# Layer 0's out-projection in plain fp32 products instead of three products of high and low parts, in a two-layer decoder kernel

**Profiler page.** The page is one execution under the profiler, slowest core; times in us unless marked ns, Lnnn a source line. Parts: engine busy times, 40 slices in busy tenths (PEclk is TensorE's granted clock), DMA queues, the critical chain, the costliest instruction groups (busy, mean ns, idle before and its releaser), DMA issues.

```text
span 1278.0 us, 15820 instructions
## 1 busy us (share of the span) xinstructions
PE 1165.4 (91%) x5608; PEld 925.3 (72%) x5608; DVE 935.6 (73%) x1133; ACT 727.1 (57%) x854; POOL 50.7 (4%) x68
## 2 busy tenths in 40 slices
PE   6977999999889986899999999999899899899893
PEld 5954778888677745788788788788677677677672
DVE  4557565444426436998988898988898998998995
ACT  3346244444113415676776677676777776777671
POOL 0136000000002200000000000000000000000000
PEclk8988999999979896999999999999999999999998
DMA  9450235666341221597897977978989999899880
GB/s 354 163 231 34 85 132 233 247 249 249 133 197 57 109 100 51 222 424 302 349 379 307 397 330 305 425 298 323 414 350 392 415 371 391 358 427 387 362 335 35
DMA packets 43950, 348.95 MB, mean 273 GB/s; under 512 B 5264, under 2 KB 11760, under 8 KB 18416
## 3 DMA queue, kind: packets, MB, share of 16 engines
q1 hardware_dynamic: 38592, 334.93, 64.7%
q10 hardware_dynamic: 5296, 13.24, 2.9%
HBM read 347.08 MB, written 1.07 MB: 272 GB/s over the span
## 4 chain that ended last, share of the span: by engine, by line
PE 68%; DVE 14%; ACT 8%; issue 5%; DMA 4%; DVEq 0%; ACTq 0%; POOL 0%; SPq 0%
PE ps L1636 15%; PE ps L1638 14%; PE ps L1637 14%; DVE gu_lo L1036 7%; PE ps L1617 6%; ACT moe_up_hi L658 4%; PE ps L1873 3%; PE ps L1874 3%; DMA dn<-in_l_exp_down 2%; PE ps L2040 2%; DMA W<-in_l_w_out 2%; DVE W L1525 1%; ACT W L696 1%; PE ps L1883 1%; PE ps L2064 1%
## 5 line engine op out<-in xcount | busy, mean ns | idle before, releaser
L1036 DVE TENSOR_TENSOR gu_lo<-gu,moe_up_hi 128x2048 fp32r<-128x2048 f32 x176 | 402.6, 2288 | 48.2 <-ACT moe_up_hi L658 47.5
L658 ACT CAST moe_up_hi<-gu 128x2048 fp32r<-128x2048 f32 x176 | 336.2, 1911 | 0.0
L1036 DVE TENSOR_TENSOR dn_lo<-dn,moe_dn_hi 128x2048 fp32r<-128x2048 f32 (+1 forms) x88 | 177.6, 2019 | 10.1 <-ACT moe_dn_hi L658 10.1
L1873 PE MATMUL ps<-moe_up_hi,xg_hi 128*128 128x512 f32 x352 | 151.4, 430 | 24.0 <-DVE gu_lo L1036 24.0
L658 ACT CAST moe_dn_hi<-dn 128x2048 fp32r<-128x2048 f32 (+1 forms) x88 | 149.9, 1704 | 10.9 <-PE ps L1638 7.3
L1636 PE MATMUL ps<-moe_up_hi,xg_hi 128*128 128x512 f32 x352 | 140.0, 398 | 9.8 <-DVE gu_lo L1036 7.6
L1637 PE MATMUL ps<-gu_lo,xg_hi 128*128 128x512 f32 x352 | 138.0, 392 | 0.0
L1638 PE MATMUL ps<-moe_up_hi,xg_lo 128*128 128x512 f32 x352 | 137.9, 392 | 0.0
L1874 PE MATMUL ps<-gu_lo,xg_hi 128*128 128x512 f32 x352 | 137.9, 392 | 0.0
L658 ACT CAST hT_hi<-ps 128x256 fp32r<-128x256 f32 x66 | 24.6, 373 | 189.3 <-PE ps L2031 98.4
L1873 PEld LDWEIGHTS ps<-moe_up_hi,xg_hi 128*128 128x128 f32 x352 | 66.1, 188 | 61.3 <-DVE gu_lo L1036 42.9
(11 more groups left out here) (277 smaller groups left out, 2037.2 us busy)
## 6 DMA issues: line engine op xcount, KB each, us to landing
gu<-in_l_exp_gate_up SPq DMA_DIRECT2D x88, 2048.0 KB, 12.7
dn<-in_l_exp_down SPq DMA_DIRECT2D x88, 1024.0 KB, 12.4
gu<-in_l_ffn_gate_up SPq DMA_DIRECT2D x11, 2048.0 KB, 9.3
dn<-in_l_ffn_down SPq DMA_DIRECT2D x11, 1024.0 KB, 4.7
W<-in_l_w_out ACTq DMA_DIRECT2D x2, 4096.0 KB, 17.6
W<-in_l_w_in SPq DMA_DIRECT2D x4, 1608.0 KB, 13.8
W<-in_l_w_cols SPq DMA_DIRECT2D x5, 1024.0 KB, 13.0
gu<-in_l_cmpk_w SPq DMA_DIRECT2D x1, 2048.0 KB, 18.8
```

What stands on the lines that cost most here:

```text
L658: return nc.scalar.copy(dst, src)
L1036: return v.tensor_tensor(dst, src, hi.bitcast(F32), ALU.subtract)
L1873: mm(dst, x_both(k), high[h][:, k % 4 * HALF:(k % 4 + 1) * HALF], start=(k == 0), stop=False)
```

**Timings so far.**

| what | value |
|---|---|
| time, median of 3 runs | 1279.21 us (1277.52 to 1279.73) |
| the profiled execution's own time | 1279.75 us |
| its span in the profile | 1278.0 us |
| TensorE busy | 1165.4 us, 91% |
| VectorE busy | 935.6 us, 73% |
| ScalarE busy | 727.1 us, 57% |
| GpSimd busy | 50.7 us, 4% |
| mean granted TensorE clock | 0.964 of full speed |

**Task.**

```python
def even_layer(x, rel_bias, w_in, ..., w_out, ln1_g, ln1_b, ffn_gate, ffn_up, ffn_down, ln2_g, ln2_b):
    ...
    out_a = banded_gqa(...)
    out_b = nsa_attention(...)
    mix = jnp.concatenate([out_a.reshape(Bn, S, A_Q), out_b.reshape(Bn, S, B_Q)], axis=-1)
    x = layer_norm(ALPHA * x + mix @ w_out, ln1_g, ln1_b)
    return layer_norm(ALPHA * x + swiglu(x, ffn_gate, ffn_up, ffn_down), ln2_g, ln2_b)
```

**Modification.** The high and low parts of `w_out` and of the mix are no longer made. ScalarE copies each summed group to SBUF as plain fp32 (`mix_turn0`), the out-projection multiplies fp32 by fp32, one `matmul` call per chunk in place of three, and the wait for the load of `w_out` moves from ScalarE's pipeline (step 4) to the out-projection on TensorE.

```diff
@@ gpsimd
-                if 4 <= i < 4 + WO_P:
-                    k = i - 4
-                    pool.wait_ge(wo_hi_made, k + 1)
-                    nc.gpsimd.tensor_tensor(w_out_lo[:, k, :], w_out[:, k, :], w_out_hi[:, k, :].bitcast(F32),
-                                            ALU.subtract).then_inc(wo_lo_p, 1)
@@ scalar
-            def mix_hi0(i):
+            def mix_turn0(i):
                 chunks, tok = group_place(i)
                 act.wait_ge(at[0]["o"], i + 1)
-                copy(xTh[:, chunks, tok], ps[6][:, 0:S].rearrange("p (j q) -> p j q", j=2)).then_inc(mix_hi_made, 1)
+                copy(xT[:, chunks, tok], ps[6][:, 0:S].rearrange("p (j q) -> p j q", j=2)).then_inc(mix_turned, 1)
...
-                if 4 <= i < 4 + KD:
-                    if i == 4:
-                        act.wait_ge(ld_wout, 16)
-                    copy(w_out_hi[:, i - 4, :], w_out[:, i - 4, :]).then_inc(wo_hi_made, 1)
@@ vector
-            def mix_lo0(i):
-                chunks, tok = group_place(i)
-                dve.wait_ge(mix_hi_made, group_of(i) + 1)
-                low(mixT_lo[:, chunks, tok], ps[6][:, 0:S].rearrange("p (j q) -> p j q", j=2), xTh[:, chunks, tok])\
-                    .then_inc(mix_lo_made, 1)
...
-                if i >= SUM and closes_group(i - SUM):
-                    mix_lo0(i - SUM)
...
-                if 5 + WO_P <= i < 5 + KD:
-                    k = i - 5
-                    dve.wait_ge(wo_hi_made, k + 1)
-                    low(w_out_lo[:, k, :], w_out[:, k, :], w_out_hi[:, k, :]).then_inc(wo_lo_v, 1)
@@ tensor, values0
                 if group_of(i) and kind != "W":
-                    pe.wait_ge(mix_lo_made, group_of(i))
+                    pe.wait_ge(mix_turned, group_of(i))
@@ tensor, out_proj0
-                pe.wait_ge(mix_lo_made, 8 if tt else 6)
+                pe.wait_ge(mix_turned, 8 if tt else 6)
+                pe.wait_ge(ld_wout, 16)
                 if tt == 0 and half:
                     pe.wait_ge(at[0]["biased"], 4 * N0)
                 for k in range(first, first + n):
-                    if tt == 0 and half == 0:
-                        pe.wait_ge(wo_lo_p if k < WO_P else wo_lo_v, k % WO_P + 1)
-                    last = three(ps[OUT0_BANK[2 * tt + half]][:, :], xTh[:, k, tok], mixT_lo[:, k, tok],
-                                 w_out_hi[:, k, cols], w_out_lo[:, k, cols], k == 0, k == KD - 1)
+                    last = mm(ps[OUT0_BANK[2 * tt + half]][:, :], xT[:, k, tok], w_out[:, k, cols],
+                              start=(k == 0), stop=(k == KD - 1))
```

More of the change, by code:

```diff
@@ L258, in build @@
         x0_lo = part("x0_lo", "gu0", 0, KD * S)[:, :].rearrange("p (k s) -> p k s", k=KD)
-        w_out_hi = part("w_out_hi", "gu2", 0, KD * D)[:, :].rearrange("p (k c) -> p k c", c=D)
-        w_out_lo = part("w_out_lo", "W", 0, KD * D)[:, :].rearrange("p (k c) -> p k c", c=D)
-        mixT_lo = part("mixT_lo", "dn1", 0, KD * S)[:, :].rearrange("p (k s) -> p k s", k=KD)
         w_in1 = W[:, 0:KD * W1_COLS].rearrange("p (k c) -> p k c", c=W1_COLS)
@@ L308, in build @@
         blk_made, cmp_pe, cmp_v, cmp_a = sem("blk_made"), sem("cmp_pe"), sem("cmp_v"), sem("cmp_a")
-        mix_hi_made, mix_lo_made = sem("mix_hi_made"), sem("mix_lo_made")
-        wo_hi_made, wo_lo_p, wo_lo_v = sem("wo_hi_made"), sem("wo_lo_p"), sem("wo_lo_v")
+        mix_turned = sem("mix_turned")
         gates_exp, gates_made = sem("gates_exp"), sem("gates_made")
@@ L377, in build @@
         N0, TURN, SUM = len(units0), 3, 4
-        WO_P = KD // 2
         def group_of(i):
@@ L770, in _ @@
                 if i >= SUM and closes_group(i - SUM):
-                    mix_hi0(i - SUM)
+                    mix_turn0(i - SUM)
                 if i == 2:
@@ L1847, in _ @@
                 if i >= N0:
-                    out_proj0(0, (i - N0) // 2, (i - N0) % 2 * WO_P, WO_P)
+                    out_proj0(0, (i - N0) // 2, (i - N0) % 2 * KD // 2, KD // 2)
             out_proj0(1, 0, 0, KD)
```

**Predicted.** Layer 0's attention pipeline was taken as bound by ScalarE's wait for w_out, not TensorE's work; -8 + 2.7 - 1.3 + 0.1 = -6.5 us gave 1272.7 us, range 1268.5 to 1277.5 us.

**Effect.** The kernel now needs 0.69% less time.

The changed kernel takes 1269.96 us (median of 4 runs, 1269.23 to 1271.22) against 1279.4 us for the kernel before on the same chip: the ratio is 0.9931, with a 95% interval of 0.9918 to 0.9943, or 8.8 us less by the ratio. The profiled execution's span is 1267.5 us (1278.0 us before). The direction and the range were right; the gain is larger than the 6.5 us that were forecast. The profiled execution of the changed kernel (1269.23 us) is the fastest of its four, so the two traces lie 10.5 us apart where the medians lie 9.4 us apart.

The account below looks back on a forecast made before the run.

Parts of the forecast that it names:

- The sum: Whole change: -8 + 2.7 - 1.3 + 0.1 = -6.5 us, passed on to the end by the feed-forward's TensorE chain.
- The wait for the weights: Step 4 of layer 0's attention pipeline: ScalarE idles 6.0 us for the w_out load; an estimated 4.6 us is recovered.
- The lighter engines: Layer 0 up to 123 us: lighter VectorE, ScalarE and GpSimd give about 3.5 us more; most removed work hides.
- The added time of TensorE: Layer 0's out-projection: an fp32 block takes 6.88 us against 5.5 us; 1.35 us more each, 5.4 us for four.
- the two blocks laid between the last steps: First two out-projection blocks, between the last pipeline steps: their added TensorE time costs 2.7 us in full.
- The fourth block: Last out-projection block: cost about 6.7 us at a partly low clock, should cost 6.9 us at the full one.
- The norm: Layer norm behind the second block: started late behind VectorE's feed-forward low parts; with these moved ahead, 1.3 us gained.
- the third block: Out-projection block beside the layer norm: its 6.9 us on TensorE sets the time there, where transposes came 8.1 us later.
- GpSimd: Low parts of the weights on GpSimd: removed work, most of it hidden behind other engines; no separate size given.

**Why the prediction was right, and what it missed.**

The changed kernel takes 0.9931 of the time before, 8.8 us less. The main cause is the side work that making high and low parts laid on ScalarE, VectorE and GpSimd inside the attention pipeline. With all of that side work in place, fp32 products and no wait for the weights, the kernel took 0.9997 of the time before: 8.4 us of side work. Put back alone in the changed kernel, the low parts of the mix cost 5.4 us, ScalarE's eight casts 2.6 us and VectorE's four subtractions 1.2 us (the last within its uncertainty); these sum to 9.2 us, where the three together measured 8.6 us.

**The sum: right in total, wrong in its parts.** The prediction set 8 us of gain (4.6 us from the wait, 3.5 us from lighter engines) against 1.5 us of net loss in and behind the out-projection. In the two traces 10.8 us are gained ahead of its first product, and 1.5 us are lost from there to the transposes (25.5 us before, 27.0 us now). By the runs, the wait and the side work together are worth 10.4 us (1.0012 with both on fp32 products, against 0.9931). So the miss of 2.3 us lies in the gain, and its two parts were wrong in opposite ways: the runs give 1.9 us for the wait and 8.4 us for the engines. That the total came as close as 2.3 us is in part luck.

**The wait for the weights: the step that was mis-sized.** The prediction took the 6.0 us for which ScalarE stood for the load of `w_out` as the largest item and counted 4.6 us of it as recovered. The trace seems to bear that out, as VectorE's next step of the compressed branch starts 4.0 us earlier than before. But the wait put back alone in the changed kernel (1271.55 us) costs 1.7 us, give or take 2.6 us, and taken alone out of a kernel with fp32 products and all side work it is worth 1.9 us, give or take 1.8 us. In the kernel before, the stall reached VectorE through the low part of the mix, for which VectorE stood 5.94 us behind ScalarE. That hand-off does not explain the small price, as the wait is worth about the same with it (1.9 us) and without it (1.7 us). What the traces show is that the stall ran beside slow work of TensorE: with the wait alone put back, ScalarE got going at 91.01 us, but the 16 products that VectorE's step needs took 3.62 us at a granted clock of 0.50 and ended at 92.40 us, and VectorE idled 3.92 us for them. In the kernel with only VectorE's four subtractions put back, where ScalarE waits for no load, VectorE idled 3.92 us there as well. That this covers the whole of the difference to 4.6 us is not shown.

**The lighter engines: mis-sized the other way.** The prediction gave 3.5 us to less work on VectorE, ScalarE and GpSimd, where the runs gave 8.4 us, and listed the low parts of the mix at 0.42 us each, most of it as hidden. It left out the wait in front of them. With them alone put back (1275.06 us), VectorE waits seven times for ScalarE's copy, 7.1 us in all, and everything behind it in VectorE's fixed order, the compressed branch and the next unit's bias, waits too. TensorE idled 0.92 us for one such product, was busy for 2.35 of 4 us, and the next 4 us ran at a granted clock of 0.50, the lower of its two levels (1.2 GHz), where the changed kernel had 1.00; eight score records take 2.03 us there instead of 1.09 us. That the wait and not the bare work of 0.42 us makes the price is read from this trace; no run parts the two.

**The added time of TensorE: right.** Four chunks take 3.63 us instead of 2.95 us, as the 0.17 us a chunk read from layer 1's fp32 projection had said. The prediction had 2.7 us for the two blocks laid between the last steps; the part of them ahead of the last sums cost 2.0 us, and 0.7 us fell behind them. With only the products exchanged and everything else as before, the kernel took 1.0012 (1.0001 to 1.0023) of the time before, 1.5 us more, while the four blocks together are 5.4 us longer on TensorE (32 chunks at 0.17 us). The fourth block was to cost 0.1 us more; it took 6.92 us before (149.88 to 156.80 us) and takes 6.87 us.

**The norm: right in mechanism, nearly in size.** The prediction said that VectorE's low parts of the feed-forward weights would leave the path, and that the third block would run where TensorE had idled. They ended at 142.8 us before, 5.2 us behind the last sums, and end at 128.0 us now, before the last sums are done:

```profile
123.47 4.49 DVE L1021 TENSOR_TENSOR gu_lo<-gu,ffn_up_hi 128x2048 fp32r<-128x2048 f32 x2
```

From the end of the second block to the transposes it was 8.2 us and is 7.05 us, 1.15 us less where 1.3 us were forecast.

**GpSimd: counted as hidden, and partly so.** Alone in the changed kernel, GpSimd's four subtractions cost 4.0 us; on top of the other side work they cost nothing measurable (0.9997 with them, 0.9998 without), and out of the kernel before they are worth 1.5 us. They do delay VectorE: before the change, one product of 128x16 numbers took 1608 ns and ended within 0.05 us of GpSimd's subtraction; without that neighbour it takes 175 ns.

```profile
103.34 2.34 POOL L584 TENSOR_TENSOR w_out_lo<-W,w_out_hi 128x1024 fp32r<-128x1024 f32 x1
104.11 1.61 DVE L1249 TENSOR_TENSOR route<-route,small 128x16 f32<-128x16 f32 x1 [0.18 <-DVE route L1245]
```

The Trainium skill, "SBUF — State Buffer", section "SBUF: two separate sides", says that VectorE and GpSimd share one pair of ports, held for a whole instruction as "an exclusive lock, not a bandwidth split", and that a VectorE instruction with two SBUF inputs needs it against a GpSimd instruction that reads SBUF. These traces agree: VectorE's stretched instructions have two SBUF inputs, and they are held up to within 0.3 us of the end of GpSimd's.

**What stays open.** The pieces overlap, so no list of prices sums to the result: GpSimd's 4.0 us alone and nothing on top of the rest show it best. The ranking of the pieces is less sure than the 8.4 us, for two reasons.

First, layer 1 takes a different time in each trace, though no kernel changes it: from its projection to the experts it took 133.2 us in the trace before, 132.7 us after, 130.0 us in the kernel with VectorE's four subtractions put back, and 129.3 us in the kernel before with only the products exchanged. From layer 0's first scores (71.08 us in the changed kernel) to layer 1's projection, single traces show 278.1 us for the changed kernel, 282.3 us with the wait put back, 283.4 us with GpSimd's or VectorE's subtractions, 283.6 us with the casts, 284.3 us with the low parts of the mix, and 288.2 us with all side work and no wait as well as before the change. There too the low parts of the mix are the dearest piece, but by less than 1 us.

Second, TensorE's clock differs between traces ahead of any change. In the kernel with VectorE's subtractions put back, the first of them runs at 106.62 us, but the granted clock was 0.50 already from 88 to 96 us, where the changed kernel's trace has 0.94 and 1.00. Why it is low there in some traces and not in others was not found. Part of what a trace of one kernel seems to lose against the changed kernel's is this.

**What to carry to other kernels.**

Price a step in a fixed-order pipeline with the wait in front of it, not by its own time alone: a 0.42 us subtraction that must follow another engine's copy cost 5.4 us over eight groups, and the trace shows work that TensorE needed standing behind it. A long idle time in front of a DMA is not what removing the wait gives back: 6.0 us of it were worth 1.7 to 1.9 us. Ask what would release the next step if the load had landed early; here it was TensorE's own products at the lower clock. A form that loads one engine more (here 5.4 us of TensorE) can win where it takes hand-offs out of the loop.

**What the runs showed of the hardware.**

- A VectorE instruction of 16 numbers to a partition took 1.61 us instead of 0.18 us beside a GpSimd subtraction, and GpSimd's scaling of four rows took 2.81 us instead of 1.84 us beside a VectorE subtraction of 1.39 us. Instructions of VectorE that read PSUM kept their time beside GpSimd's (the bias step of 128x128 took 0.28 us at 99.94 us in the trace before, with GpSimd's subtraction running from 99.48 to 101.84 us, and 0.29 us in the changed kernel).
- TensorE's granted clock was 0.56 to 0.59 from 108 to 116 us before the change, behind 4 us in which TensorE was busy for 1.64 us. After the change it stays at 1.00 from 92 to 152 us, with TensorE busy for 3.03 us or more of each 4 us.
- In all eleven traces of this stage the granted clock was 0.50 from 84 to 88 us, behind 76 to 80 us with TensorE busy for 0.71 to 1.87 us of 4. In six of them it was 0.86 or more in the next 4 us, in five it stayed at 0.50 for the next 8 us.
- An fp32 product of 128x128 by 128x512 came every 0.86 us in a block of eight, three fp32r products every 0.69 us, both at a granted clock of 1.00.
